# A mixture-of-experts loop on Trainium2: ScalarE takes both high halves before it evacuates the result of the block two behind

### What is the reference?

```python
    def expert_block(args):
        xblk, e = args
        g, u = jnp.split(xblk @ w_expert_gu[e], 2, axis=-1)
        return (jax.nn.silu(g) * u) @ w_expert_down[e]

    yb = lax.map(expert_block, (xb, block_e)).reshape(n_rows, d)
    routed = jax.ops.segment_sum(yb * row_w[:, None].astype(yb.dtype), row_tok, num_segments=n_tok)
```

### What does the change do?

In ScalarE's step of the expert loop, `y_evac(b - 2, p)` moves from before `h_high(b - 1)` and `x_high(b + 1, 1 - p)` to behind them. No instruction is added or removed.

```diff
             def step(b, p, here, following):
 
+                h_high(b - 1)
+                x_high(b + 1, 1 - p)
                 if here is not None:
                     y_evac(b - 2, p)
-                h_high(b - 1)
-                x_high(b + 1, 1 - p)
                 if here is None:
                     act.wait_ge(S("dn_ready"), 2)
                     w_high(1, range(4, 6))
```

### What did one profiled run look like?

One profiled execution on the slowest core, in us unless ns is written; L12 is line 12 of the kernel. 1 busy time (PEld: TensorE's weight loads), 2 busy tenths in 40 slices (PEclk: granted clock), 3 DMA queues, 4 the chain that ended last, 5 costly groups with the idle time before them and its releaser, 6 DMA issues.

```text
span 1781.5 us, 32548 instructions
## 1 busy us (share of the span) xinstructions
PE 1708.9 (96%) x7475; PEld 1240.7 (70%) x7476; DVE 1144.9 (64%) x1692; ACT 799.0 (45%) x1098; POOL 540.3 (30%) x578
## 2 busy tenths in 40 slices
PE   6999999998889999899999999999999999999997
PEld 1545454445854477788888787888888887888874
DVE  4773775403877869667539788654768588275647
ACT  0211112122231032467538687554767677265534
POOL 2000000004832320134334344433444344333442
PEclk9999999999999999999999999999999999999999
DMA  9752000011334241768959899867789789587764
GB/s 381 284 212 96 1 0 0 1 37 42 107 145 181 107 166 54 287 212 296 284 105 358 285 358 342 309 161 223 226 312 327 190 312 378 122 292 210 229 202 199
DMA packets 95503, 357.79 MB, mean 201 GB/s; under 512 B 19389, under 2 KB 19550, under 8 KB 86757
## 3 DMA queue, kind: packets, MB, share of 16 engines
q1 hardware_dynamic: 65298, 288.49, 42.3%
q0 software_dynamic: 30160, 68.76, 17.1%
q10 hardware_dynamic: 4, 0.02, 0.0%
HBM read 330.96 MB, written 70.62 MB: 225 GB/s over the span
## 4 chain that ended last, share of the span: by engine, by line
PE 77%; DMA 11%; DVE 5%; issue 2%; ACT 2%; SPq 1%; POOL 0%; ACTq 0%; DVEq 0%; POOLq 0%
PE psum L1356 8%; PE psum L1357 8%; PE psum L1358 8%; DMA sum_rows<-arena,idxs 8%; PE psum L1082 7%; PE psum L1187 5%; PE psum L1380 4%; PE psum L1379 4%; PE psum L1378 4%; PE psum L1343 4%; PE psum L1091 4%; PE psum L1029 3%; PE psum L1122 3%; DMA raw_weights<-in_w_gu 2%; DVE arena L1711 1%
## 5 line engine op out<-in xcount | busy, mean ns | idle before, releaser
L1972 DVE TENSOR_TENSOR split_weights<-raw_weights,split_weights (+1 forms) x366 | 428.7, 1220 | 44.4 <-ACT split_weights L698 32.8
L698 ACT ACTIVATE arena<-psum 128x1024 f32<-128x1024 f32 (+6 forms) x187 | 154.6, 831 | 514.0 <-PE psum L1082 107.1
L698 ACT ACTIVATE split_weights<-raw_weights (+1 forms) x366 | 364.1, 1059 | 38.1 <-issue 23.3
L1356 PE MATMUL psum<-split_weights,split_rows 128*128 (+1 forms) x832 | 334.8, 402 | 4.6 <-DVE split_rows L1961 2.3
L1357 PE MATMUL psum<-split_weights,split_rows 128*128 (+1 forms) x832 | 326.5, 392 | 0.0
L1358 PE MATMUL psum<-split_weights,split_rows 128*128 (+1 forms) x832 | 326.5, 392 | 0.0
L654 POOL DMA_INDIRECT sum_rows<-arena,idxs x102 | 178.3, 1748 | 242.3 <-DMA sum_rows<-arena,idxs 201.3
L1356 PEld LDWEIGHTS psum<-split_weights,split_rows 128*128 128x128 f32 x832 | 157.9, 190 | 38.3 <-issue 5.5
L1358 PEld LDWEIGHTS psum<-split_weights,split_rows 128*128 128x128 f32 x832 | 156.8, 188 | 33.3
L1357 PEld LDWEIGHTS psum<-split_weights,split_rows 128*128 128x128 f32 x832 | 157.2, 189 | 30.5
L640 POOL COPY idxg<-idxT 128x1 uint32 (+1 forms) x107 | 73.7, 689 | 342.8 <-DVE split_rows L1961 270.7
(11 more groups left out here) (312 smaller groups left out, 2311.3 us busy)
## 6 DMA issues: line engine op xcount, KB each, us to landing
raw_weights<-in_w_gu SPq DMA_DIRECT2D x62, 2048.0 KB
raw_weights<-in_w_dn SPq DMA_DIRECT2D x62, 1024.0 KB
arena<-in_w_ada SPq DMA_DIRECT2D x12, 2048.0 KB, 8.6
arena<-in_toks SPq DMA_DIRECT2D x18, 512.0 KB, 9.2
arena<-job_rows SPq DMA_DIRECT2D x16, 512.0 KB, 3.7
arena<-in_w_vog SPq DMA_DIRECT2D x1, 4160.0 KB, 14.0
arena<-in_w_qk SPq DMA_DIRECT2D x1, 4096.0 KB, 17.2
arena<-in_w_out SPq DMA_DIRECT2D x2, 2048.0 KB, 9.3
```

What stands on the lines that cost most here:

```text
L698: return act.activation(o, i, ACT.Copy)
L1356: mm(bank(3 + p), xk, part(par, 0, 512 * k), start=(k == 0), stop=False)
L1972: tt(cols(wsplit, (1 - par) * (2 * WE) + (WE + 1024 * c), 1024), cols(raw, (1 - par) * WE + 1024 * c, 1024), high, ALU.subtract).then_inc( ...
```

### How fast was the old version?

| | before |
|---|---|
| median of three runs | 1786.39 us (1782.23 to 1788.58) |
| the profiled execution, time / span | 1783.3 us / 1781.5 us |
| TensorE matmul (PE) | 1708.9 us, 96% of the span |
| VectorE (DVE) | 1144.9 us, 64% |
| ScalarE (ACT) | 799.0 us, 45% |
| GpSimd (POOL) | 540.3 us, 30% |
| mean granted TensorE clock | 0.993 |

### What happened to the run time?

The kernel needs nearly the same time, 0.28% more.

| | before | after |
|---|---|---|
| median | 1786.70 us (1782.23 to 1788.90) | 1791.14 us (1790.28 to 1792.99) |
| ratio, 95% interval | | 1.0028 (1.0018 to 1.0038) |
| span of the profiled execution | 1781.5 us | 1790.7 us |

The change makes the kernel slower by 0.28%: about 5 us by the ratio, 4.4 us between the medians.

What follows compares the result with a forecast made beforehand. The prediction took TensorE to set the pace in the expert loop, held up recurrently only by waits for `hx`. Lifting 7 us of these plus about 1 us of refilling gave 8 us: 1778 us, range 1769 to 1788.

Steps and rivals of the forecast that it cites:

- TensorE sets the pace, and the only wait that recurs is for `hx`: In the expert loop TensorE's only recurring wait is for `hx`: 9.7 us before matmuls, 12.2 us before `h_transposes` weight loads.
- The delay of the weight casts by about 1 us: In 26 steps where ScalarE waits for the down projection's end, `y_evac` ahead of the weight casts delays them about 1 us.
- VectorE hides most of that delay behind `x_low`: On VectorE, `x_low` (1.21 us) was expected to cover most of the about 1 us by which weight casts come later.
- The other side: Consecutive new-weight steps: `hx` about 0.5 us late in some 30, 15 us lost against 8 won, 1793 us; slower 0.14.
- The gain of 7 us from the wait for `hx`: On TensorE in the expert loop, two thirds of the 10 to 12 us of waiting for `hx` lifted: 7 us.
- 1 us of refilling TensorE: On TensorE, refilling behind each lifted wait for `hx` no longer needed: about 1 us won.

Runs made afterwards that it cites:

- run 18: Not a run label: part of "`y_evac` had run 18 times right behind a weight cast", a count of times in the kernel before; no kernel or measured time belongs to it.

### Why was the prediction wrong?

The prediction was 1778 us, a gain of 8 us, with a range of 1769 to 1788 us; the kernel took 1791.14 us against 1786.70, slower by 0.28%.

The main cause of the outcome: with the evacuation moved behind both high halves, ScalarE's first weight cast starts 0.90 us later in the steps that matter. VectorE's row of four `w_low` and the `h_rows` behind it move with it, and the hidden rows `hx` end 0.81 us after the next step's start instead of 0.11 us before it. In the traces 21 of 102 steps of the loop, on time before, then cost 9.3 us together, counted above the 9.35 us that a step takes when nothing holds TensorE up. With the change kept and only `h_rows` moved ahead of one `w_low`, these 21 steps cost 0.0 us and the kernel took 1782.99 us, 8.2 us less than the change.

- **TensorE sets the pace, and the only wait that recurs is for `hx`: right.** Most steps take 9.35 us in every kernel, and the loss went through `hx`. Where `hx` is late, all of `gate_up` stands behind two short transposes, although the first operands of `gate_up` were ready 2.3 us before it began in one such step (the first low half of its weights ended at 813.31 us, the matmul began at 815.62). The Trainium skill ("TensorE: Matmul & The Clock Gate", Part 3, "The mechanism") says that matmuls start and end strictly in program order; the trace agrees.

- **The delay of the weight casts by about 1 us: right in size, put in the wrong steps.** The prediction counted it in the 26 steps in which ScalarE waited for the end of the down projection before it evacuated. There the delay does no harm: in the 25 of them that have a step of the loop behind them, `hx` ends 1.45 to 1.56 us ahead of its start, before the change and after. None of the 21 steps comes behind one of them. In the steps that these 21 come behind, `y_evac` had run 18 times right behind a weight cast, without any wait and under the transposes, and three times it had waited for the scatter-add. Now, in one of the 21 followed through both traces, ScalarE idles for 1.03 us and runs the evacuation afterwards, and the casts start 0.90 us later.

- **"VectorE hides most of that delay behind `x_low`": this step failed.** In the step followed through the traces none of it was hidden: 0.90 us later on ScalarE became 0.91 us later at `w_low` and 0.92 us at the end of `h_rows`. It looked as if there were slack, since the first cast ended at 805.93 us and `x_low` only at 806.57 us before the change. But between the arrival of the cast and the start of `w_low` VectorE's sequencer has six register instructions to run, from 805.97 to 806.52 us, and these ended 0.05 us before `x_low` did. The 0.64 us of apparent slack was taken. After the change they stand bare, from 809.21 to 809.77 us, and `w_low` starts at 809.81 us, 0.64 us after the end of the cast and 0.91 us after `x_low`.

- **The other side was seen, and priced too unlikely.** The prediction named steps with new weights one after the other, in which VectorE has no slack: `hx` late by 0.5 us in some 30 steps, 15 us, against 8 us won, 1793 us; slower had a chance of 0.14. The condition was right: each of the 21 steps comes behind two blocks in a row with new weights. The size was 9.3 us, 0.44 us a step, against little won.

- **The gain of 7 us from the wait for `hx`, and 1 us of refilling TensorE: wrong.** The scatter wait of ScalarE did go, from 101.4 to 6.7 us, but the steps that were late before stayed late without it. Of the 20.2 us above 9.35 us a step before the change, 13.5 us lie in 13 steps of one dense stretch, between about 970 and 1124 us, in which nearly every block brings new weights, and 12.4 us of those were left. With `h_rows` moved ahead of one `w_low`, the order of before, with 110.5 us of scatter wait, took 1782.49 us and the changed order, with 18.5 us, took 1782.99 us: the wait was worth nothing that the times show. The 1 us of refilling came from no row; what the trace shows is about 0.5 us in a newly late step, as issue time and longer first matmuls.

- **The clock isn't the cause.** The profiled execution of the change has one stretch of 3.4 us at half clock inside the loop that the profile before lacks. But the 21 steps lie elsewhere. They come back with the evacuation put between the two high halves (9.6 us, 1794.82 us), whose trace has no such stretch after 752 us, and they vanish where `h_rows` alone is moved, whose trace has one, at 1073.96 us, and which is 8.2 us faster than the change.

The sums over the steps come from one trace of each kernel. They differ by 7.7 us before and after, of which about 0.9 us is the clock, and the medians by 4.4 us; what is left between them is within the scatter of single runs (1782.23 to 1788.90 us before) and not explained further.

What holds the dense stretch is not settled. It costs 12.2 to 14.6 us above 9.35 us a step in the kernels before and after and in all four variants that were run. The window table of 1010 to 1110 us, inside it, before and after:

```profile
1010.00:1110.00 100.00, 94.12 (x448) 77.72 (x447) 87.10 (x98) 79.59 (x98) 44.28 (x39) 1.00 0.97 345
```

```profile
1010.00:1110.00 100.00, 94.72 (x448) 78.05 (x447) 86.65 (x97) 80.93 (x98) 36.29 (x41) 1.00 0.98 350
```

The DMA engines are busy 0.97 and 0.98 of that time and move 345 and 350 GB/s, against 0.78 and 0.77 at 245 and 241 GB/s from 750 to 960 us. The DMA traffic, for the loading of the weights above all, is thus the likely limit, and VectorE with 87% the next; this is argued and not shown, as no run took either away.

### What carries over to other kernels?

A wait that is large in the profile is worth only what it delays past a deadline: ask in which steps it stands and whether those are late, before its sum is counted as gain. An instruction that runs while its engine would wait anyway is free; moved behind that wait, it delays whatever stands next on the engine, and that costs time in the steps in which the engine behind has no slack. And before a delay is taken as hidden, add the sequencer's work between a semaphore and the instruction it lets go to the time of the producer.

### What did the runs show of the hardware?

- The price of a late operand on TensorE is steep at its edge: in the traces before and after, steps in which `hx` ended at up to 0.37 us after the step's start took at most 9.36 us, those at 0.81 to 0.82 us took 9.77 to 9.92 us, although the two transposes that read `hx` come up only 0.89 us after the start. With the evacuation behind the casts of the down weights `hx` ended at 0.37 to 0.42 us in many steps, and these took 9.37 to 9.52 us. In this loop `hx` has to be there about half a microsecond before its turn.
- Six register instructions of VectorE's sequencer for the addresses of one `w_low`, with the gaps between them, took 0.56 us (809.21 to 809.77 us), half as long as the `w_low` itself (1.22 us). They run beneath a running instruction if the semaphore comes early enough, and in the open if it doesn't.
